# GLA outputs in alternating pairs, and a narrow input product in four column groups

### What is the reference?

```python
z = h @ w_in
gq, gk, gv, gg, gr, mq, mk, mv, mo, mi, mf, su = _split_cols(z)   # gr: 16 columns, mi and mf: 6 each

def step(s, inp):                      # GLA, one chunk
    qc, kc, vc, lac = inp
    b = jnp.cumsum(lac, axis=2)
    b_last = b[:, :, -1:, :]
    q_dec = qc * jnp.exp(b)
    k_inv = kc * jnp.exp(-b)
    o_inter = jnp.einsum('bhck,bhkv->bhcv', q_dec, s)
    att = jnp.where(mask, jnp.einsum('bhik,bhjk->bhij', q_dec, k_inv), 0.0)
    o = o_inter + jnp.einsum('bhij,bhjv->bhiv', att, vc)
    ...
```

### What does the change do?

Two parts. The narrow product holds its weights in 32 columns instead of 70 and sends contraction chunk c to column group c mod 4 of the array, so four partial sums lie on 128 partitions; ScalarE copies them out, and a matmul with a folding matrix (made by GpSimd at the start) adds them up and puts the three results at partitions 0, 32 and 64 as before. The GLA outputs issue the products of a pair's two heads alternately instead of one head after the other.

```diff
-        wsmall = at(GV + 2 * T, KC * 70).rearrange("p (c n) -> p c n", n=70)
+        wsmall = at(GV + 2 * T, KC * 32).rearrange("p (c n) -> p c n", n=32)
+        small_id, small_fold = at(GV + 2 * T + KC * 32, 32), at(GV + 2 * T + KC * 32 + 32, 70)
+        small_parts = at(SM + T, T)
...
-            for lo, n, dst in ((0, 16, 0), (16, 6, 32), (22, 6, 64)):
-                sp.dma_start(wsmall[:, :, dst:dst + n],
-                             a["w_s"].rearrange("p (c n) -> p c n", c=KC)[:, :, lo:lo + n]).then_inc(wsmall_in, 16)
+            sp.dma_start(wsmall[:, :, 0:28], a["w_s"].rearrange("p (c n) -> p c n", c=KC)).then_inc(wsmall_in, 16)
...
+            step(pool.tensor_tensor(small_id, ident[:, 0:32], ident[:, 32:64], ALU.add))
+            step(pool.tensor_tensor(small_id, small_id, ident[:, 64:96], ALU.add))
+            step(pool.tensor_tensor(small_id, small_id, ident[:, 96:128], ALU.add))
+            step(pool.memset(small_fold, 0.0))
+            for lo, n, dst in ((0, 16, 0), (16, 6, 32), (22, 6, 64)):
+                step(pool.tensor_copy(small_fold[:, dst:dst + n], small_id[:, lo:lo + n]))
...
+            def small_sums():
+                act.wait_ge(small_made, 1)
+                act.activation(small_parts, PS[:, 3072:3072 + T], ACT.Copy).then_inc(small_out, 1)
+
             def small_rows():
-                act.wait_ge(small_made, 1)
+                act.wait_ge(small_made, 2)
...
                     if job == SMALL // 2:
+                        small_sums()
+                    if job == SMALL // 2 + 1:
                         small_rows()
...
             def small_product():
-                pe.wait_ge(wsmall_in, 48)
+                pe.wait_ge(wsmall_in, 16)
                 for lo, w in ((0, TP), (TP, TS)):
                     for c in range(KC):
-                        ins = mm(PS[0:70, 3072 + lo:3072 + lo + w], wsmall[:, c, :], hT[:, c, lo:lo + w],
-                                 start=c == 0, stop=c == KC - 1)
+                        r = 32 * (c % 4)
+                        ins = mm(PS[r:r + 32, 3072 + lo:3072 + lo + w], wsmall[:, c, :], hT[:, c, lo:lo + w],
+                                 start=c < 4, stop=c >= KC - 4)
+                ins.then_inc(small_made, 1)
+
+            def small_folded():
+                pe.wait_ge(consts_made, 6)
+                pe.wait_ge(small_out, 1)
+                for lo, w in ((0, TP), (TP, TS)):
+                    ins = mm(PS[0:70, 3072 + lo:3072 + lo + w], small_fold, small_parts[:, lo:lo + w], start=True, stop=True)
                 ins.then_inc(small_made, 1)
...
-                for hh in range(2):
-                    r = slice(GDK * hh, GDK * hh + GDK)
-                    v = slice(P * (2 * p + hh), P * (2 * p + hh) + P)
-                    if n < 4:
-                        out = bank(4 + hh, P * n, P)
-                        ins = mm(out, gvT[:, n, v], att_p[:, n % 2, hh], start=True, stop=True)
-                        for k in range(4):
-                            c = 4 * n + k
-                            if c:
-                                ins = mm(out[:, GC * k:GC * k + GC], g_Sm[r, c], gq[r, GC * c:GC * c + GC],
-                                         start=False, stop=True, skip_group_check=True)
-                    else:
-                        out = bank(2 + hh, 256, TS)
-                        ins = mm(out, gvT[:, n, v], att_s[:, hh], start=True, stop=True)
-                        for b in range(NSEQ):
-                            ins = mm(out[:, SLEN * b:SLEN * b + SLEN], g_S0m[r, b],
+                heads = [(hh, slice(GDK * hh, GDK * hh + GDK), slice(P * (2 * p + hh), P * (2 * p + hh) + P)) for hh in range(2)]
+                if n < 4:
+                    for hh, r, v in heads:
+                        ins = mm(bank(4 + hh, P * n, P), gvT[:, n, v], att_p[:, n % 2, hh], start=True, stop=True)
+                    for c in range(4 * n, 4 * n + 4):
+                        for hh, r, v in heads if c else ():
+                            ins = mm(bank(4 + hh, GC * c, GC), g_Sm[r, c], gq[r, GC * c:GC * c + GC],
+                                     start=False, stop=True, skip_group_check=True)
+                else:
+                    for hh, r, v in heads:
+                        ins = mm(bank(2 + hh, 256, TS), gvT[:, n, v], att_s[:, hh], start=True, stop=True)
+                    for b in range(NSEQ):
+                        for hh, r, v in heads:
+                            ins = mm(bank(2 + hh, 256 + SLEN * b, SLEN), g_S0m[r, b],
                                      gq[r, TP + SLEN * b:TP + SLEN * b + SLEN], start=False, stop=True,
                                      skip_group_check=True)
...
                 if slot == SMALL:
                     small_product()
+                if slot == SMALL + 2:
+                    small_folded()
```

More of the change, by code:

```diff
@@ L919, in ml_logs @@
                 act.wait_ge(gla_oout, 6)
-                act.wait_ge(small_out, 3)
+                act.wait_ge(small_out, 4)
                 act.wait_ge(gla_kvs, 3)
@@ L2057, in s5_outputs @@
                 if i == 0:
-                    pe.wait_ge(small_out, 3)
+                    pe.wait_ge(small_out, 4)
                 if i >= 2:
```

### What did one profiled run look like?

One profiled execution on the slowest core, in us unless ns is written; L12 is line 12 of the kernel. 1 busy time (PEld: TensorE's weight loads), 2 busy tenths in 40 slices (PEclk: granted clock), 3 DMA queues, 4 the chain that ended last, 5 costly groups with the idle time before them and its releaser, 6 DMA issues.

```text
span 4364.8 us, 63138 instructions
## 1 busy us (share of the span) xinstructions
PE 4220.2 (97%) x26460; PEld 3758.4 (86%) x26460; DVE 2830.1 (65%) x3861; ACT 1292.3 (30%) x1408; POOL 996.8 (23%) x628
## 2 busy tenths in 40 slices
PE   6999999999999899999999999999999999999997
PEld 3777787776689798777777899999999999999996
DVE  2489211413443425888887688877777788888885
ACT  2000101212221312433344344443333333333332
POOL 1000000001100100000000222228777455545430
PEclk8999999998899899999999999999999999999999
DMA  9211211118842224666666688889999999999984
GB/s 389 51 58 59 76 57 64 58 58 324 330 156 86 92 69 134 207 202 207 207 207 202 226 312 318 314 311 397 387 384 384 341 326 329 333 335 329 331 311 147
DMA packets 295940, 994.31 MB, mean 228 GB/s; under 512 B 42696, under 2 KB 112008, under 8 KB 233528
## 3 DMA queue, kind: packets, MB, share of 16 engines
q1 hardware_dynamic: 208728, 652.83, 42.9%
q0 software_dynamic: 48320, 279.88, 16.6%
q10 hardware_dynamic: 38688, 58.73, 3.6%
HBM read 917.71 MB, written 73.64 MB: 227 GB/s over the span
## 4 chain that ended last, share of the span: by engine, by line
PE 85%; DMA 7%; DVE 6%; ACT 2%; issue 1%; POOL 0%; SPq 0%; DVEq 0%; POOLq 0%; ACTq 0%
PE PS L2227 13%; PE PS L2356 8%; PE PS L2357 8%; PE PS L2358 8%; PE PS L2479 7%; PE PS L2480 7%; PE PS L2481 7%; DMA arena<-in_peer_ut 5%; PE PS L2230 4%; PE PS L2381 3%; DVE blk_lo L1735 3%; PE PS L2383 3%; PE PS L2382 3%; PE PS L1988 2%; PE PS L2451 2%; PE PS L2337 2%
## 5 line engine op out<-in xcount | busy, mean ns | idle before, releaser
L1735 DVE TENSOR_TENSOR blk_lo<-arena,blk_hi 128x2048 fp32r<-128x2048 f32 x272 | 623.4, 2292 | 259.8 <-ACT blk_hi L1109 247.3
L2356 PE MATMUL PS<-h_hi,blk_hi 128*128 128x320 f32 (+1 forms) x2496 | 774.3, 310 | 4.6 <-issue 2.3
L2357 PE MATMUL PS<-h_lo,blk_hi 128*128 128x320 f32 (+1 forms) x2496 | 766.8, 307 | 2.0 <-issue 2.0
L2358 PE MATMUL PS<-h_hi,blk_lo 128*128 128x320 f32 (+1 forms) x2496 | 766.3, 307 | 2.4 <-issue 2.3
L801 POOL DMA_INDIRECT arena<-in_peer_v,attw x256 | 484.0, 1891 | 804.8 <-DVE arena L1851 716.5
L1109 ACT ACTIVATE blk_hi<-arena 128x2048 fp32r<-128x2048 f32 x272 | 520.7, 1914 | 415.9 <-DMA arena<-in_peer_ut 412.2
L2479 PE MATMUL PS<-co_hi,ev_hi 128*128 128x320 f32 x2048 | 633.9, 310 | 3.1 <-issue 2.2
L2481 PE MATMUL PS<-co_hi,ev_lo 128*128 128x320 f32 x2048 | 633.5, 309 | 0.0
L2480 PE MATMUL PS<-co_lo,ev_hi 128*128 128x320 f32 x2048 | 633.5, 309 | 0.0
L2227 PE MATMUL PS<-arena 128*128 128x288 f32 x2176 | 552.6, 415 | 2.1 <-DVE arena L1294 2.1
L2227 PEld LDWEIGHTS PS<-arena 128*128 128x128 f32 x2176 | 416.9, 193 | 121.7 <-issue 3.3
(11 more groups left out here) (462 smaller groups left out, 5977.7 us busy)
## 6 DMA issues: line engine op xcount, KB each, us to landing
arena<-in_peer_ut SPq DMA_DIRECT2D x256, 1024.0 KB
arena<-in_peer_v SPq DMA_DIRECT2D x256, 512.0 KB
arena<-in_w_ada SPq DMA_DIRECT2D x38, 2048.0 KB, 10.5
arena<-in_w_f SPq DMA_DIRECT2D x17, 2048.0 KB, 7.9
activation_scratch<-arena ACTq DMA_DIRECT2D x128, 160.0 KB
gate_scratch<-arena ACTq DMA_DIRECT2D x10, 2048.0 KB, 11.9
arena<-activation_scratch SPq DMA_DIRECT2D x32, 640.0 KB
arena<-gate_scratch SPq DMA_DIRECT2D x32, 640.0 KB
```

Of the source, the lines that this page charges most:

```text
L1735: tt(blk_lo[k][:, :], blk_raw[k], blk_hi[k][:, :].bitcast(F32), ALU.subtract).then_inc(blk_lo_made, 1)
L2356: mm(out, hi[:, c], h_part[0][:, c, cols], start=c == 0, stop=False)
L2357: mm(out, hi[:, c], h_part[1][:, c, cols], start=False, stop=False)
L2358: ins = mm(out, lo[:, c], h_part[0][:, c, cols], start=False, stop=c == KC - 1)
```

### What were the times without the change?

| | |
|---|---|
| time, median of 3 runs | 4361.94 us (4349.87 to 4363.82) |
| profiled execution | 4366.57 us, its span 4364.8 us |
| mean granted clock of TensorE | 0.976 |
| PE busy | 4220.2 us (97%) |
| PE weight loads busy | 3758.4 us (86%) |
| VectorE / ScalarE / GpSimd busy | 2830.1 / 1292.3 / 996.8 us |
| chain that ended last, by engine | PE 85%, DMA 7%, VectorE 6%, ScalarE 2% |

### What happened to the run time?

The edit saved 0.92% of the run time.

The changed kernel takes 4318.65 us (median of 4; 4311.51 to 4324.94) against 4359.68 us before (median of 4). The ratio is 0.9908, 95% interval 0.9895 to 0.9921: 34 to 46 us less, 41 by the medians. The forecast was 4335 us in a range of 4320 to 4350.

What follows compares the result with a forecast made beforehand. The tensor engine was taken as the limit from 120 to 735 us; 10 us from the narrow product and 17 us from overlapping state products made 27 us off 4361.9, so 4335 us, range 4320 to 4350.

Steps and rivals of the forecast that it cites:

- PE is the limit in this stretch, so all of it reaches the end: From 120 to 735 us the tensor engine hardly waits, so time taken off its queue should come off the end.
- The narrow product gives 10 us: Narrow product in four column groups: 15.9 us less 4.7 for the new records and 1.0 for the fold, 10 us saved.
- The copy ahead of the fold: Before the fold of the narrow product: the copy has a whole half job, about 4 us, to hide in.
- The state products of the two heads overlap in full, 17 us: GLA outputs: two row groups halve today's state product time, 11 us for 180 records plus 6 us for 96 sample ones.
- Putting the full-row products side by side adds 1 to 2 us: GLA outputs: placing the two full-row products side by side may add 1 to 2 us of gain.
- Some may be given back to the clock: High end of the range: some gain given back to the clock, whose mean grant of 0.976 moves runs by 14 us.
- a loss that denser work might bring: No-gain case: the 17 us fall away and denser work lowers the granted clock by 0.4% (17 us): 4369 us.

Runs made afterwards that it cites:

- GLA part alone: Kernel before with only gla_outputs replaced by the new alternating one, narrow product as before: 4325.81 us against 4356.63, ratio 0.9935.
- narrow part alone: Changed kernel with the old gla_outputs, so only the narrow product in four column groups with its fold is new: 4347.72 us, ratio 0.9981.

### Why was the prediction right in direction and missed its range?

The main cause of the measured gain is overlap on the tensor engine, as forecast: matmuls that use different rows or different column groups of the array, placed next to each other in its queue, run at the same time. Counted from start to start, the narrow product with its fold went from 15.8 to 5.0 us and the GLA outputs from 46.1 to 26.3 us, 30.6 us in all. The input projection, which holds both, became 33.4 us shorter (882.9 to 849.5), and two measurements of the change gave 41 us (34 to 46) and 39 us (30 to 41). The forecast was 27 us with a range that ended at 4320; the time was 4318.65. Its two terms, 10 and 17 us, were sized well. What failed are the two terms that its sum put at nothing: the full-row products side by side (2.8 us) and the clock (about 9 us by the estimate below).

**PE is the limit in this stretch, so all of it reaches the end.** Right. The GLA part alone gave 31 us and the narrow product alone 9, and their sum is what both gave together. PE was busy for the whole of the GLA stage before and after (207.2 of 207.2 us, 182.2 of 182.2).

**The narrow product gives 10 us.** Right: 15.8 us became 4.0, the fold cost 1.0, so 10.8; alone it measured 4 to 12 us. The copy ahead of the fold hid as expected: its 0.64 us ended at 138.49 us, and the fold began at 141.22.

**The state products of the two heads overlap in full, 17 us.** Right: 34.2 us in the queue became 17.1. It was read from products in four row groups that took 46 ns a record against 125 in a single group; two groups gave 63 ns (16 records in 1.01 us). That rows are what matters was shown by the same alternation with both heads on one set of rows: 16 records took 1.90 us and all state products 34.1 us, nearly all of the gain gone. The Trainium skill bears on it in "TensorE: Matmul & The Clock Gate", Part 3, Packing small matmuls: a weight load overlaps with matmuls in flight "only when row_grp differs". For the two halves of the rows this case agrees. For column groups on the same rows it does not, and the measurement decides: 64 loads of about 108 ns, 6.9 us, went by in the 4.0 us of the narrow product.

**Putting the full-row products side by side adds 1 to 2 us.** This step failed by size, and the sum left it out (10 + 17 = 27): it gave 2.8 us. Two of them in a row take 0.64 us from start to the next start, two apart 0.42 each, which makes 2.4 us in 12 tiles, and the sample tiles add 0.4 us. The step also had the wrong weight. With the full-row products first and nothing alternating, the state products alone fell from 34.2 to 26.1 us in the queue, and the kernel by 11 to 21 us. The old order held them apart with a full-row product that needs the whole array; the new place of that product gives 10.8 us of the 19.8, the alternation 9.0. The Trainium skill, in "TensorEngine Tiling (Array Packing)", Key Properties, says that changing the tiling mode drains the engine; the shorter full-row pairs agree with it.

**Some may be given back to the clock.** This step failed by sign. The forecast had the clock at nothing in its sum and otherwise only as a loss that denser work might bring. The mean granted clock rose instead, from 0.9754 in 36 executions of the kernel before to 0.9772 in 9 of the changed one. If all work at the lower of the two levels (1.2 of 2.4 GHz) takes twice as long, as the projection's products did (one started every 0.52 us against 0.25), then the time multiplied by one minus the mean clock estimates what the lower level costs: 107 us before, 98 us with the change, so about 9 us given back. The same estimate makes 98 us with the GLA part alone, 103 us with the full-row products first, and 96 us with the state products left out. It makes 111 us with the narrow part alone.

The traces show where. The clock of the GLA stage was 0.94 before and 0.96 with the change; it was 0.99 with the GLA part alone, where the stage shrank by 30.7 us for 19.8 us gone from the queue. With the state products left out it ran at 1.00 and shrank by 51.6 us, though only 38.0 us of queue had gone, and the kernel gained 45 to 62 us. So in this kernel the state products cost more than their own length: stretches at 1.2 GHz come with them. How many is not settled by their length alone, as the clock was 0.96 with 34.1 us of them on one set of rows, and 0.94 and 0.92 with as much in the old order. What decides it no run here separates.

What stays open: 30.6 us of work and about 9 us of clock make 40, and the medians say 41 and 39. The traces do not show all of these 9 us. In the changed kernel the GLA stage shrank by 5 to 6 us more than the queue (207.2 - 182.2 - 19.8 = 5.2; in the second trace 207.2 - 181.1 - 19.8 = 6.3). The projection ahead of it, in turn, gave only 8.7 of the 10.8 us (412.2 to 403.5), because one more stretch at the lower level stood there, and the stage behind the projection took 200.5 us against 195.9. Each trace is a single execution, and executions of one kernel differ by up to 23 us. The first pair of profiles could tell still less: the one trace of the kernel before had 12.3 us too many in its expert stage (500.3 us, 488 in all other traces), where PE once waited 6.6 us on "issue" and then ran below full clock.

### What carries over to other kernels?

Where matmuls fill only half of the rows or a quarter of the columns, order them in the queue so that neighbours use different parts of the array, and keep matmuls that need the whole array out from between them: here that second point alone gave 10.8 of 19.8 us. Find the price by a pair of rows, the start-to-start time of such products in one group and in several. The mean length of a record does not move, and sums of busy times count the overlapping ends of groups twice (21.9 for 19.8 us here). When such products are shortened in a stretch where the granted clock is below 1.0, the time that comes back can differ from their own (5 to 14 us more in the GLA stage of the traces in which it was shortened), and see that two traces differ by the change and not by a stall before believing their difference.

### What did the runs show of the hardware that was not expected?

- Products of two disjoint halves of the rows overlap even when they stand in two blocks, if nothing needs the whole array between them: 16 records in 1.48 us from start to next start (553.68 to 555.16), against 2.0 us for the two blocks with a full-row product between them and 1.01 us in alternation.
- Sixteen contraction chunks in four column groups took 9.2 us in blocks of four and 4.0 us in alternation, against 15.8 us in a single group. That the overlap reaches some records ahead, but not over a whole block, is a reading of these times and was not tested by itself.
- Stretches at the lower clock came with half-row products of few columns: 0.94 and 0.92 in the stage with them one after the other, 0.96, 0.96 and 0.99 with two at a time, 1.00 without them, while PE counts as busy for all of the stage each time.
- Alternating the output banks brings next to nothing by itself: with one set of rows, 16 records of 32 columns took 1.90 us with the banks in alternation and 2.0 us without, and all state products 34.1 us against 34.2.
